# Tile 0 of a decoder layer goes ahead of tile 1, with queries, scores and choices as jobs per tile and head

## The chip, the cores and the metric

One core of one Trainium2 chip runs the kernel. The metric is the device time of one execution in microseconds (us); lower is better. Engines are named as in the profile: PE is TensorE, DVE is VectorE, ACT is ScalarE, POOL is GpSimd and SP is SyncE. SP and POOL issue all transfers.

## The reference, cut to what matters

Two layers work on 256 tokens of width 1024. Each has a token mixer (a convolution group, an RWKV-7 group, a native-sparse-attention group) and then a PEER expert mixer:

```python
cs = jax.nn.silu(c)
for l in range(DEPTH):                                   # 2
    sh1, sc1, g1, sh2, sc2, g2 = split(cs @ ada_w[l] + ada_b[l], 6)
    h = _rmsnorm(x, norm1_g[l]) * (1.0 + sc1) + sh1
    p_conv, p_rwkv, p_q, p_kv, p_gate = split(h @ w_in[l])
    mix = concatenate([conv(p_conv), rwkv(p_rwkv), nsa(p_q, p_kv, p_gate)])
    x = x + g1 * (mix @ w_out[l])
    h2 = _rmsnorm(x, norm2_g[l]) * (1.0 + sc2) + sh2
    x = x + g2 * _peer(h2, ...)
return _rmsnorm(x, final_g)

def _peer(h, wq, k1, k2, u, v):                          # per token, 8 heads
    q = h @ wq
    s1, s2 = q[..., :half] @ k1.T, q[..., half:] @ k2.T   # 128 keys each
    v1, i1 = top_k(s1, 16); v2, i2 = top_k(s2, 16)
    sc, ci = top_k(v1[:, None] + v2[None, :], 16)        # 16 experts of 16384
    e = i1[ci // 16] * 128 + i2[ci % 16]
    act = gelu(u[e] . h) * softmax(sc)
    return sum over heads and choices of act * v[e]
```

Every token takes 8 x 16 rows of `u` and as many of `v`, of 4 KB each. That is 537 MB over the two layers and all tokens.

## The kernel before, in words

The 256 tokens are two tiles of 128. All engine programs are written out by hand, with semaphores between them. A table `SCHEDULE` (line 1811) is walked by the programs of PE, ACT and DVE alike, each taking from it the parts that are its own, and it sets the order of the matrix inversion (`level`, `join`), the recurrence (`solve`, `chunk`, `update`), the attention (`attend`, `turn`, 16 units, 8 of tile 0 and then 8 of tile 1) and some of the modulation (`mod`, `reduce`). After the table ends, the layer goes on in plain code.

A layer has these stages. (1) The first four chunks of `ada_w` become shift and scale of the first norm, spread over all partitions as rows of width 1024 (`modulation`, lines 1286 to 1305; DVE weights and sums most of a chunk in `reduce_chunk`, lines 840 to 851). (2) `w_in` is multiplied in six chunks (line 1323), with the convolution on DVE beside it (line 887). (3) Compression, pair products and the inversion. (4) Solve, recurrence and the attention of tile 1. (5) The output projection of both tiles (line 1665), each followed by `x` plus its part, norm and transposes. (6) The experts.

In the expert stage, 32 groups of 8 (token tile x one choice of one head) are worked through; groups 0 to 15 are tile 0 and 16 to 31 tile 1, two groups to a head. For each entry of a group POOL gathers 128 rows of `u` and 128 rows of `v` (line 507, one indirect transfer each of 512 KB). Both rings have 8 places (`RING`). DVE multiplies a `u` row with its token and sums (line 1223), ACT takes gelu and makes a diagonal matrix (line 785), and PE adds diagonal x `v` into PSUM (line 1716). POOL gathers `u` of group g and `v` of group g - 1 in turns: a `u` place is free once DVE has used it, a `v` place once PE has. Ahead of a group POOL copies its indices (line 513), for which it waits on `choice_ready`.

Which experts are taken is found by a query product (`queries`, line 1676, both tiles and one head at a time), a product with the keys (`key_scores`, line 1701) and `choose(t, h)` on DVE (line 1170), which waits for the scores. On PE the scores of head h + 2 and the queries of head h + 3 stand between the two groups of head h (lines 1748 to 1754); on DVE `choose(0, h + 1)` stands ahead of the first group of head h and `choose(1, h)` ahead of the second (lines 1249 to 1256). All four banks 4 to 7 hold scores.

SP loads weights in the order of `CHUNKS` through two places of a ring, six chunks of `ada_w` and the first of `peer_wq` through two more places (`wearly`).

## Time and profile before

| | us |
|---|---|
| median of 3 runs (2231.84 to 2247.47) | 2239.51 |
| the profiled execution | 2232.37 |
| its span | 2230.6 |

Mean granted clock 0.949 of full speed. The two layers look alike. In the span of the first, the `w_in` products begin at 49.5 us, the solve at 246.2, the output projection at 297.6, the first gather at 347.3, DVE's first expert product at 360.9, and PE ends the sums at 1111.2. In the second the first expert product starts at 1466.9 and the sums end at 2217.0. A row of a timeline gives start and length in us, engine and line, the operation and what it wrote and read, the count, and in brackets how long the engine stood idle before it and what released it.

### The profile page before, as it was taken

The numbers are of one execution on the slowest core, as the hardware profiler recorded it, in microseconds if no ns is written. First come the engines' busy times: TensorE is split into PE (matmuls) and PEld (weight loads), VectorE is DVE, ScalarE is ACT, GpSimd is POOL, SyncE is SP. The second block draws the span as 40 slices with busy tenths as digits, with TensorE's granted clock in tenths as the row PEclk, the third lists the DMA queues.
The fourth block names the chain that finished last, engine by engine and source line by source line (L and its number), as shares of the span: only waits on it lengthen the run. The fifth ranks groups of instructions, "written<-read, shape, count | busy, mean of one in ns | idle before, by whom it ended". The sixth has DMA issues, their size and how long they took to land. (4 is left out here: it accounts for less than half of the span.)

```text
span 2230.6 us, 20941 instructions
## 1 busy us (share of the span) xinstructions
PE 1727.7 (77%) x5841; PEld 917.8 (41%) x5841; DVE 1325.4 (59%) x3030; ACT 445.0 (20%) x1028; POOL 1171.4 (53%) x1196
## 2 busy tenths in 40 slices
PE   5999986788776677667779999868887666776776
PEld 3887654344322222222248876534433222222222
DVE  4945558788885444444359555577788754444443
ACT  1132231212122111111111332211222211111111
POOL 2000005777777777777520000067777777777774
PEclk9978998999999999999979799989999999999999
DMA  8650237999999999999887402479999999999997
GB/s 307 241 197 1 76 109 265 336 364 355 346 365 345 348 390 371 352 360 367 299 318 252 156 1 79 151 266 358 351 349 361 361 349 355 365 367 364 366 364 272
DMA packets 210027, 646.66 MB, mean 290 GB/s; under 512 B 19012, under 2 KB 30624, under 8 KB 209952
## 3 DMA queue, kind: packets, MB, share of 16 engines
q0 software_dynamic: 147456, 536.94, 65.1%
q1 hardware_dynamic: 62496, 108.78, 13.9%
q8 instruction: 40, 0.66, 0.1%
q14 instruction: 35, 0.29, 0.0%
HBM read 644.59 MB, written 1.05 MB: 289 GB/s over the span
## 5 line engine op out<-in xcount | busy, mean ns | idle before, releaser
L1716 PE MATMUL bank<-scratch,nsa 128*128 128x512 f32 x2048 | 1017.4, 627 | 409.9 <-DMA scratch<-in_peer_v_dram,idx_cur 349.9
L1223 DVE CUSTOM_DVE_ANT_0 scratch<-scratch,tok 128x1024 f32<-128x1024 f32 x512 | 616.4, 1224 | 501.1 <-DMA scratch<-in_peer_u_dram,idx_cur 497.3
L1716 PEld LDWEIGHTS bank<-scratch,nsa 128*128 128x128 f32 x2048 | 364.6, 195 | 1053.5 <-issue 506.6
L507 POOL DMA_INDIRECT scratch<-in_peer_v_dram,idx_cur x512 | 576.5, 1126 | 156.1 <-issue 135.1
L507 POOL DMA_INDIRECT scratch<-in_peer_u_dram,idx_cur x512 | 548.2, 1071 | 208.3 <-issue 116.0
L785 ACT ACTIVATE nsa<-ident,act_w 128x128 f32<-128x128 f32 x512 | 205.4, 401 | 1081.8 <-PE bank L1716 1054.5
L513 POOL COPY idx_cur<-idx_all 128x8 int32 (+1 forms) x64 | 20.3, 317 | 647.1 <-DVEq L1206 646.8
L1323 PE MATMUL bank<-hT,wring 128*128 128x256 f32 x640 | 144.1, 388 | 0.2 <-DMA wring<-in_w_in_dram 0.2
L1323 PEld LDWEIGHTS bank<-hT,wring 128*128 128x128 f32 x640 | 124.7, 195 | 18.9 <-issue 1.0
L1293 PE MATMUL bank<-wring,cT 128*128 128x512 f32 x72 | 40.5, 697 | 30.2 <-DMA wring<-in_ada_w_dram 30.2
L1665 PE MATMUL bank<-wring,mixT 128*128 128x512 f32 x128 | 56.3, 595 | 5.4 <-DVE mixT L1122 3.7
L1461 PE MATMUL bank<-scratch 128*128 128x128 f32 x448 | 57.3, 287 | 0.6 <-DVE scratch L1032 0.6
L1689 PE MATMUL bank<-hT,wring 128*128 128x256 f32 x256 | 56.6, 379 | 0.0
L1461 PEld LDWEIGHTS bank<-scratch 128*128 128x128 f32 x448 | 54.6, 201 | 2.4 <-issue 2.4
L1689 PEld LDWEIGHTS bank<-hT,wring 128*128 128x128 f32 x256 | 48.1, 191 | 6.2
L692 ACT ACTIVATE tok<-bank,stat 128x128 f32<-128x128 f32 (+1 forms) x64 | 26.4, 416 | 111.7 <-DVE stat L1082 111.7
L887 DVE SCALAR_TENSOR_TENSOR conv<-conv,cols_p 128x256 f32<-128x256 f32 x120 | 47.7, 478 | 0.0
L846 DVE SCALAR_TENSOR_TENSOR tok<-scratch,cT,tok 128x512 f32<-128x512 f32 x56 | 42.1, 752 | 2.0
L779 ACT ACTIVATE gel<-hid 128x8 f32<-128x8 f32 x64 | 13.4, 209 | 147.4 <-DVE hid L1223 147.3
L1223 DVE DVE_READ_ACCUMULATOR2_ANT hid<- 128x1 f32 x512 | 42.0, 82 | 0.0
L1570 PE MATMUL bank<-nsa 64*128 64x256 f32 (+1 forms) x128 | 39.9, 393 | 0.0
L1082 DVE TENSOR_REDUCE stat<-bank 128x2 f32<-128x256 f32 (+1 forms) x32 | 17.8, 557 | 36.7 <-PE bank L1572 36.4
(314 smaller groups left out, 1574.6 us busy)
## 6 DMA issues: line engine op xcount, KB each, us to landing
wring<-in_ada_w_dram SPq DMA_DIRECT2D x24, 1024.0 KB, 7.4
scratch<-in_ada_w_dram SPq DMA_DIRECT2D x24, 1024.0 KB, 10.6
wring<-in_w_in_dram SPq DMA_DIRECT2D x20, 1024.0 KB, 7.3
wring<-in_w_out_dram SPq DMA_DIRECT2D x8, 1024.0 KB, 6.2
wring<-in_peer_wq_dram SPq DMA_DIRECT2D x8, 1024.0 KB, 6.3
scratch<-in_peer_u_dram,idx_cur POOLq DMA_INDIRECT x512, 6.2
scratch<-in_peer_v_dram,idx_cur POOLq DMA_INDIRECT x512, 6.2
scratch<-in_peer_wq_dram SPq DMA_DIRECT2D x4, 1024.0 KB, 7.1
```

The source lines that it names most:

```text
L507: pool.indirect_dma_start(ring[:, k, :], None, table, bass.IndirectOffsetOnAxis(ap=at, axis=0)).then_inc(landed[k], 16)
L785: act.activation(diag[k % 2], ident[:, :], ACT.Copy, scale=act_w[:, b * GROUP + k:b * GROUP + k + 1])\
L846: ins = stt(out=total, in0=weights(i, k), scalar=cT[:, k:k + 1], in1=total, op0=ALU.mult, op1=ALU.add)
L887: ins = stt(out=cval[:, i, :], in0=win, scalar=col(row), in1=cval[:, i, :], op0=ALU.mult, op1=ALU.add)
L1223: dve.tensor_tensor_reduce(out=row, in0=row, in1=tok3[:, t, :], scale=1.0, scalar=0.0, op0=ALU.mult, op1=ALU.add, accum_out=hid[:, b * GRO ...
L1293: ins = mm(to[:, :], cT[:, k:k + 1].to_broadcast([P, P]), weights(i, k), start=(k == 0), stop=False)
L1323: ins = mm(bank[n % 4][:, i * SEQ:(i + 1) * SEQ], weights(ch, k)[:, cols], hT3[:, k, :], start=(k == 0), stop=(k == KC - 1))
L1461: ins = mm(bank[b + j][:, (u % 4) * P:(u % 4 + 1) * P], lhs[:, u, :], rhs[:, u, :] if rhs is not None else ident[:, :], start=True, stop=True)
L1570: mm(bank[k % 2][:, b * n:(b + 1) * n], qT[rows, h // 2, t * P:(t + 1) * P], keys[rows, h // 4, 0:n], start=True, stop=False, skip_group_c ...
L1665: ins = mm(bank[n - B_OUT][:, :], mix3[:, k, t * P:(t + 1) * P], weights(CH_OUT + i, k), start=(k == 4), stop=(k == 3))
L1689: ins = mm(bank[2 + h % 2][:, j * SEQ + t0:j * SEQ + t1], weights(CH_PEER + h // 2, k)[:, c0:c0 + P], hT3[:, k, t0:t1], start=(k == 0), st ...
L1716: ins = mm(bank[2 * t + c][:, :], diag[k % 2], v_ring[:, k, c * 512:(c + 1) * 512], start=False, stop=False, skip_group_check=True)
```

## The change

- `SCHEDULE` now runs to the end of the layer. Tile 0's output projection, norm, first query, scores and choice stand in it ahead of the last units of tile 1's attention, and tile 1's output projection stands ahead of experts group 0. Tile 1's addition and norm (`add`, `norm`, `columns`) stand between groups 0 and 1.
- A query, its scores and its choice are one job for one tile and one head (`JOBS`). There is one bank for queries (7) and one for scores (6). From head 1 on a job's parts stand round one group: `query`, `experts`, `score`, `choose`.
- Shift and scale of both norms are kept as columns (`affine`), one number per feature and partition; they are applied as the transposed normalised tile is copied out of PSUM. `u` products for tile t then need `h2` in token order, which PE transposes back (`back`).
- Chunks 4 to 11 of `ada_w` and the first of `peer_wq` pass through one place (`side`, two halves), and DVE sums all eight parts of them; of the first four PE does two parts in place of three.
- The norm of the convolution group moves forward into the `w_in` stage.
- `fetch_indices`, the gathers, `RING` and the order of groups on POOL are as before, save for a first wait on `y_psum`.

**PE around the first groups of the expert stage.** L1716 is the expert products of groups (16 to a group), L1697 scores, L1689 queries. Before:

```order
L1716 MATMUL bank<-scratch,nsa 128x512 x16
L1697 MATMUL bank<-conv,nsa 128x128 x4
L1689 MATMUL bank<-hT,wring 128x256 x16
L1716 MATMUL bank<-scratch,nsa 128x512 x32
L1697 MATMUL bank<-conv,nsa 128x128 x4
L1689 MATMUL bank<-hT,wring 128x256 x16
L1716 MATMUL bank<-scratch,nsa 128x512 x32
```

The first sixteen are group 0. The scores behind them are those of head 2, and the next are those of head 3, behind group 2. Now, from the query of head 2 for tile 0 on (L1783 expert products, L1765 scores, L1754 queries):

```order
L1754 MATMUL bank<-hT,wring 128x128 x16
L1783 MATMUL bank<-scratch,nsa 128x512 x16
L1765 MATMUL bank<-conv,side_total 128x128 x2
L1783 MATMUL bank<-scratch,nsa 128x512 x16
L1754 MATMUL bank<-hT,wring 128x128 x16
L1783 MATMUL bank<-scratch,nsa 128x512 x16
L1765 MATMUL bank<-conv,side_total 128x128 x2
L1754 MATMUL bank<-hT,side 128x128 x16
L1783 MATMUL bank<-scratch,nsa 128x512 x16
L1765 MATMUL bank<-conv,side_total 128x128 x2
```

These are groups 2, 3, 4 and 5. Scores follow groups 2, 4 and 5, and each is that of the job whose query stands just ahead of the group.

**DVE at the end of group 2.** L1274 is the product with one `u` row, L1282 the weighting, L1209 the first step of a choice:

```order
L1274 ISA scratch,nsa<-scratch,tok 128x1024 [waits u_landed6]
L1274 ISA nsa 128x1
L1274 ISA scratch,nsa<-scratch,tok 128x1024 [waits u_landed7]
L1274 ISA nsa 128x1
L1282 TENSOR_TENSOR nsa<-nsa,wexp 128x8 [waits v_used,gel_ready]
L1209 MAX conv<-bank 128x8 [waits keys_scored]
L1210 MAX_INDEX conv<-conv,bank 128x8 [waits dve_steps]
L1211 MATCH_REPLACE work<-conv,bank 128x128
```

The choice that follows DVE's part of group 2 waits for the scores that follow PE's part of group 2. The next `u` product stands behind the whole choice.

**PE ahead of the first choice.** Before, from the output projection (L1665) on; L1281 transposes a tile, L1673 the keys:

```order
L1665 MATMUL bank<-wring,mixT 128x512 x24
L1281 MATMUL bank<-ident,tok 128x128 x8
L1673 MATMUL bank<-ident,conv 128x128 x2
L1665 MATMUL bank<-wring,mixT 128x512 x8
L1689 MATMUL bank<-hT,scratch 128x128 x16
L1281 MATMUL bank<-ident,tok 128x128 x8
```

Now, the output projection being L1728 (tile 0 alone), L1704 to L1711 the group norm, L1386 and L1389 a modulation and L1352 the transposes:

```order
L1728 MATMUL bank<-wring,mixT 128x512 x8
L1705 MATMUL bank<-work,heads_mean 128x256
L1728 MATMUL bank<-wring,mixT 128x512 x8
L1711 MATMUL bank<-work,heads_mean 128x256
L1386 MATMUL bank<-side_total,stat 128x512
L1389 MATMUL bank<-brow,ident 128x128 x4
L1352 MATMUL bank<-ident,tok 128x128 x8
L1664 MATMUL bank<-nsa 128x256
```

Tile 1's half of the projection has gone from here to a place ahead of group 0, behind four units of attention.

The diff, cut:

```diff
-CHUNKS = ([("ada_w", i, 1) for i in (2, 3, 0, 1)]
+CHUNKS = ([("ada_w", i, 1) for i in (2, 0, 3, 1)]
           + [("w_in", i, 3 if i == 4 else 2) for i in W_IN_ORDER]
           + [("compression", 0, 1)]
-          + [("ada_w", i, 1) for i in range(4, 12)]
+          + [("ada_w", i, 0) for i in range(4, 12)]
...
+SIDE_AFTER = {CH_IN: (0,), CH_IN + 2: (1,), CH_IN + 4: (2,), CH_CMP: (3,), CH_OUT + 1: (4, 5, 6, 7, 8)}
+SIDE_CHUNKS = [*range(CH_MOD, CH_MOD + 8), CH_PEER]
...
-K_PE = 3
-N_COPIED = B_CMP + 8
-
-
+K_PE = 2
...
+                    pool.wait_ge(y_psum, T)
...
-                            if g == 0 and k == 4:
-
-                                pool.wait_ge(streamed, B_PEER + 2)
-                                pool.sem_inc(turns["pool"], 1)
...
+                    def shift_and_scale(i, ks):
+
+                        at = 16 * i
+                        sc, sh = (slice(at + o + ks.start, at + o + ks.stop) for o in (8, 0))
+                        gains = slice(32 + 8 * i + ks.start, 32 + 8 * i + ks.stop)
+                        s.then(tt(affine[:, sc], affine[:, sc], bias_c[:, sc], ALU.add))
+                        s.did(tt(affine[:, sc], affine[:, sc], bias_c[:, gains], ALU.mult))
+                        s.did(tt(affine[:, sh], affine[:, sh], bias_c[:, sh], ALU.add))
+                        s.wait()
+                        dve.sem_inc(affine_ready, 1)
...
-                    def choose(t, h):
-
-                        first = t == 0 and h == 0
-                        dve.wait_ge(keys0_scored if first else keys_scored, h + 1)
+                    def choose(n):
+
+                        t, h = JOBS[n]
+                        dve.wait_ge(keys_scored, n + 1)
...
+                        done = [JOBS[m] for m in range(n + 1)]
                         if t == 0:
                             dve.sem_inc(choice_ready, TOPK // GROUP)
-
-                    def normalise(nth, heads):
-
-                        n = heads.stop - heads.start
-                        w = wexp[:, heads.start * TOPK:heads.stop * TOPK].rearrange("p (h k) -> p h k", h=n)
-                        sums = stat[:, 72:72 + n]
-                        dve.wait_ge(wexp_exp, nth)
+                        if (t, h) == (0, PEER_HEADS - 1) and any(j[0] for j in done):
+                            dve.sem_inc(choice_ready, TOPK // GROUP * sum(j[0] for j in done))
+                        elif t and (0, PEER_HEADS - 1) in done:
+                            dve.sem_inc(choice_ready, TOPK // GROUP)
...
-                    for h in range(PEER_HEADS):
-                        if h < PEER_HEADS - 1:
-                            choose(0, h + 1)
-                        experts(2 * h, 0, 0)
-                        choose(1, h)
...
+                        elif part == "choose":
+                            choose(i)
+                        elif part == "weights":
+                            normalise(i)
+                        elif part == "experts":
+                            experts(i)
...
+                    def query(n):
+                        t, h = JOBS[n]
+                        i = CH_PEER + h // 2
+                        if n == 0:
+                            pe.wait_ge(kT_ready, 1)
+                            pe.wait_ge(mod_copied, 8)
+                        else:
+
+                            pe.wait_ge(q_ready, n)
+                        chunk_wait(pe, i)
+                        pe.wait_ge(hT_ready, 2 * T + 2 * t + 2)
+                        for j in range(2):
+                            c0 = (h % 2) * 256 + j * P
+                            for k in range(KC):
+                                ins = mm(bank[7][:, j * P:(j + 1) * P], weights(i, k)[:, c0:c0 + P], hT4[:, t, k, :],
+                                         start=(k == 0), stop=(k == KC - 1))
+                        ins.then_inc(q_psum, 1)
+
+                    def score(n):
+                        pe.wait_ge(q_ready, n + 1)
+                        if n == 0:
+                            pe.wait_ge(gn_inv, T + 1)
+                        else:
+                            pe.wait_ge(picked, n)
+                        for i in range(2):
+                            ins = mm(bank[6][:, i * P:(i + 1) * P], peer_q[n % 2][:, i, :], peer_kT[:, i, :],
+                                     start=True, stop=True)
+                        ins.then_inc(keys_scored, 1)
...
-                        experts(2 * h, 0)
-                        if h + 2 < PEER_HEADS:
-                            key_scores(h + 2)
-                        if h + 3 < PEER_HEADS:
-                            queries(h + 3)
-                        experts(2 * h + 1, 0)
...
+SCHEDULE += [("level", 5), ("turn", 10), ("mod", 4), ("join", 5), ("reduce", 6), ("solve", 0), ("attend", 11),
+             ("mod", 5), ("chunk", 0), ("turn", 11), ("update", 0), ("mod", 6), ("chunk", 1), ("update", 1),
+             ("y", 0), ("mean", 0), ("chunk", 2), ("affine", 0), ("variance", 0), ("attend", 12), ("update", 2),
+             ("keys", 0), ("scaled", 0), ("chunk", 3), ("turn", 12), ("update", 3), ("y", 1), ("out_nsa", 0),
+             ("mean", 1), ("out", 0), ("reduce", 7), ("variance", 1), ("scaled", 1), ("mod", 7), ("add", 0),
+             ("norm", 0), ("attend", 13), ("columns", 0), ("turn", 13), ("query", 0), ("attend", 14), ("score", 0),
+             ("back", 0), ("choose", 0), ("turn", 14), ("attend", 15), ("weights", 0), ("turn", 15), ("query", 1),
+             ("attend", 16), ("turn", 16), ("score", 1), ("attend", 17), ("choose", 1), ("out_nsa", 1), ("out", 1),
+             ("weights", 1), ("experts", 0), ("add", 1), ("norm", 1), ("columns", 1), ("experts", 1), ("back", 1)]
+JOBS = [(0, 0), (0, 1)]
+
+
+def job(t, h):
+    JOBS.append((t, h))
+    return len(JOBS) - 1
+
+
+for _h in range(1, 8):
+    _n = []
+    if _h < 7:
+        _n.append(job(0, _h + 1))
+        SCHEDULE += [("query", _n[0]), ("experts", 2 * _h), ("score", _n[0]), ("choose", _n[0])]
+    else:
+        SCHEDULE += [("experts", 2 * _h)]
+    if _h >= 2:
+        _n.append(job(1, _h - 2))
+        SCHEDULE += [("query", _n[-1]), ("experts", 2 * _h + 1), ("score", _n[-1]), ("choose", _n[-1])]
+    else:
+        SCHEDULE += [("experts", 2 * _h + 1)]
+    SCHEDULE += [("weights", _m) for _m in _n]
+SCHEDULE += [("experts", 16), ("finish", 0)]
+for _g in range(17, 32):
+    if _g in (18, 21):
+        _m = job(1, 6 + (_g == 21))
+        SCHEDULE += [("query", _m), ("experts", _g), ("score", _m), ("choose", _m), ("weights", _m)]
+    else:
+        SCHEDULE += [("experts", _g)]
+SCHEDULE += [("finish", 1)]
...
```

## Rows read from the trace of the kernel before

**Rows 1.** The page: busy times of the engines, and two lines of the forty slices.

```profile
PE 1727.7 (77%) x5841; PEld 917.8 (41%) x5841; DVE 1325.4 (59%) x3030; ACT 445.0 (20%) x1028; POOL 1171.4 (53%) x1196
...
DMA  8650237999999999999887402479999999999997
GB/s 307 241 197 1 76 109 265 336 364 355 346 365 345 348 390 371 352 360 367 299 318 252 156 1 79 151 266 358 351 349 361 361 349 355 365 367 364 366 364 272
```

**Rows 2.** The page, costliest groups: what POOL's index copy waited for.

```profile
L513 POOL COPY idx_cur<-idx_all 128x8 int32 (+1 forms) x64 | 20.3, 317 | 647.1 <-DVEq L1206 646.8
```

**Rows 3.** Windows: length, busy PE, PEld, DVE, ACT, POOL (instructions), clock, DMA share, GB/s.

```profile
159.80:165.00 5.20, 5.20 (x21) 3.55 (x20) 0.97 (x4) 0.60 (x1) 0.00 (x0) 0.70 0.00 0
175.30:181.30 6.00, 6.00 (x22) 4.09 (x21) 0.69 (x1) 0.60 (x1) 0.00 (x0) 0.61 0.01 3
200.00:250.00 50.00, 50.00 (x364) 40.29 (x362) 27.80 (x64) 18.13 (x53) 0.00 (x0) 1.00 0.00 1
371.00:395.00 24.00, 17.65 (x37) 6.62 (x38) 18.59 (x54) 6.56 (x14) 18.48 (x17) 0.93 0.91 321
600.00:1000.00 400.00, 274.95 (x563) 96.64 (x561) 211.68 (x449) 67.70 (x165) 304.36 (x293) 0.98 0.97 359
```

**Rows 4.** Groups by line, 600 to 1000 us: count, busy, mean ns, idle before.

```profile
L1223 DVE CUSTOM_DVE_ANT_0 scratch<-scratch,tok 128x1024 f32<-128x1024 f32 x140 | 169.9, 1225 | 174.4 <-DMA scratch<-in_peer_u_dram,idx_cur 173.7 <-DVE idx_all L1204 0.6
```

**Rows 5.** Timeline of DVE, layer 0: start, length, line, names, [idle before].

```profile
336.27 0.29 DVE L1164 MAX8 work<-bank 128x8 f32<-128x128 f32 x1
...
360.91 1.23 DVE L1223 CUSTOM_DVE_ANT_0 scratch<-scratch,tok 128x1024 f32<-128x1024 f32 x1 [0.20 <-DVE idx_all L1204]
...
395.65 0.30 DVE L1164 MAX8 work<-bank 128x8 f32<-128x128 f32 x1 [2.41 <-PE bank L1697]
...
405.64 1.23 DVE L1223 CUSTOM_DVE_ANT_0 scratch<-scratch,tok 128x1024 f32<-128x1024 f32 x1 [0.19 <-DVE idx_all L1204]
```

**Rows 6.** Timeline of PE, layer 0: first and last diagonal products of group 0.

```profile
371.21 3.61 PE L1716 MATMUL bank<-scratch,nsa 128*128 128x512 f32 x4 [13.68 <-ACT nsa L785]
...
392.69 1.96 PE L1716 MATMUL bank<-scratch,nsa 128*128 128x512 f32 x4 [1.75 <-DMA scratch<-in_peer_v_dram,idx_cur]
```

**Rows 7.** Timeline of POOL, layer 0: gathers at the start of the expert stage.

```profile
351.21 0.94 POOL L507 DMA_INDIRECT scratch<-in_peer_u_dram,idx_cur  x1 [0.30 <-issue]
352.46 0.93 POOL L507 DMA_INDIRECT scratch<-in_peer_u_dram,idx_cur  x1 [0.30 <-issue]
...
362.96 1.16 POOL L507 DMA_INDIRECT scratch<-in_peer_u_dram,idx_cur  x1 [5.60 <-DVE hid L1223]
...
387.15 0.94 POOL L507 DMA_INDIRECT scratch<-in_peer_v_dram,idx_cur  x1 [0.30 <-issue]
```

**Rows 8.** Timeline of DVE, layer 1: the same place as Rows 5.

```profile
1466.86 1.23 DVE L1223 CUSTOM_DVE_ANT_0 scratch<-scratch,tok 128x1024 f32<-128x1024 f32 x1 [0.19 <-DVE idx_all L1204]
...
1500.95 0.30 DVE L1164 MAX8 work<-bank 128x8 f32<-128x128 f32 x1 [2.24 <-PE bank L1697]
...
1510.86 1.23 DVE L1223 CUSTOM_DVE_ANT_0 scratch<-scratch,tok 128x1024 f32<-128x1024 f32 x1 [0.19 <-DVE idx_all L1204]
```

**Rows 9.** Timeline of PE, layer 0: four places of the dense stages.

```profile
49.48 57.50 PE L1323 MATMUL bank<-hT,wring 128*128 128x256 f32 x256
...
252.46 1.94 PE L1293 MATMUL bank<-wring,cT 128*128 128x512 f32 x4
...
328.40 3.73 PE L1689 MATMUL bank<-hT,scratch 128*128 128x128 f32 x32
...
341.27 7.07 PE L1689 MATMUL bank<-hT,scratch 128*128 128x256 f32 x32
```

**Rows 10.** Timeline of DVE, layer 0: a normalisation, a reduction, tile 1's normalisation.

```profile
40.00 1.28 DVE L830 SCALAR_TENSOR_TENSOR tok<-x_sb,stat,mod 128x1024 f32<-128x1024 f32 x1
...
57.45 5.48 DVE L846 SCALAR_TENSOR_TENSOR tok<-scratch,cT,tok 128x512 f32<-128x512 f32 x7
...
331.93 1.28 DVE L830 SCALAR_TENSOR_TENSOR tok<-x_sb,stat,mod 128x1024 f32<-128x1024 f32 x1 [0.34 <-ACT stat L553]
```

942 lines of the change are left out of this document (496 added, 446 removed).

## The prediction

> **What bounds the kernel now.** I read the page first. No engine is busy throughout: PE has 77% and DVE 59%, but the transfers are busy 0.9 and more in 24 of the 40 slices, at some 360 GB/s in nearly all of these [rows 1]. They are the expert stages. Between them lie two stretches with a share down to 0, where PE is busy all the time, as from 200 to 250 us [rows 3]. So the kernel is two things twice over: a dense part in which PE and the chains on it set the pace and no expert row can be fetched, and an expert part that runs at the pace of the gathers. In 600 to 1000 us the transfers are busy 0.97, PE 275 of 400 us and DVE 212 [rows 3], and DVE's 140 products with `u` rows waited 173.7 us for `u` rows and for nothing else of note [rows 4]. That gives the pace of a group: 400 / (140 / 8) = **22.9 us**. POOL waited 646.8 us, in two pieces, for the first choice of a layer [rows 2]. While it lasts, no expert row is fetched.
>
> The third thing to read is where a choice waits. At 395.65 DVE starts a choice after 2.41 us of waiting for PE's scores [rows 5], and in layer 1 after 2.24 us [rows 8]. These scores stand on PE behind group 0, while DVE has already done group 1. PE lags DVE, since `v` of a group is gathered in turns with `u` of the next. Before, the choice comes one group of DVE's later than the group that its scores stand behind, so this lag costs 2.4 us.
>
> **The change, part by part.** The sum is made against the profiled execution, 2232.4 us, of which 2230.6 are the span; the median of the runs is 2239.5, 7.1 us higher.
>
> *1. Scores behind a group, and the choice behind the same group on DVE.* The order of PE and DVE in the section on the change shows it: choice n waits for scores that stand behind PE's part of group g, and DVE's group g + 1 stands behind choice n. PE's part of g needs the eight `v` rows of g, whose gathers alternate with those of `u` of g + 1. After these sixteen gathers both rings are full or unissued: the next `u` place is free only when DVE works on g + 1, and the next `v` gather stands behind that on POOL. So the transfers run dry while PE ends, scores, and DVE chooses. The length of such a group is in the trace of before, because its first group runs just so. DVE starts group 0 at 360.91 with all of its `u` rows landed; POOL issues from 362.96 to 387.15 the sixteen gathers [rows 7]; PE ends group 0 at 392.69 + 1.96 = 394.65 [rows 6]; the choice starts at 395.65; DVE's next group after it starts at 405.64 [rows 5]. From 360.91 to 405.64 is 44.7 us. In layer 1 the same is 1510.86 - 1466.86 = 44.0 us [rows 8]. DVE did another choice and another group within this time, which do not lengthen it, since it waited for PE at the end.
>
> That is the upper end. The lower: 2.05 us from DVE's start to the first gather, fifteen more at the fastest spacing in the rows, 352.46 - 351.21 = 1.25 us, so 18.8; 5.5 us from the last issue to PE's start on it (392.69 - 387.15); 2.0 on PE; 1.0 to the choice; 10.0 for the choice: 39.3 us. At the steady pace (22.9 / 16 = 1.43 us a gather) the fifteen take 21.5 and the sum is 42.0. I take 43.3, between that and the measured 44.0 to 44.7, nearest the rows that are the thing itself. Against a plain group that is 43.3 - 22.9 = **+20.4 us** (16.4 to 21.8).
>
> How many: scores follow groups 2, 4 to 13, 15, 18 and 21, which is 14 in a layer (16 jobs less the two ahead of group 0). 14 x 20.4 = **+285.6 us**. In the other groups nothing changes: they start with landed rows and then run at 22.9.
>
> *2. Tile 1's norm between groups 0 and 1.* The transposes of tile 1 stand on PE behind group 0, ACT's squares behind its diagonals of group 0, and DVE needs both before `columns` and group 1. So group 0 is of the same sort: 33.7 us to PE's end, then about 5.0 (squares and root 1.9, half a normalisation 0.6, which is half of 1.28 [rows 10], transposes 1.0, column copies and hops 1.5) and 38.7 - 22.9 = **+15.8 us** (11 to 18). DVE's addition for tile 1 lies beside the gathers and costs nothing.
>
> *3. The earlier start.* Ahead of the first `u` product I count, for layer 0:
> the first stage, where DVE's wide products with gain, scale and shift go (1.28 and 1.23 us for each tile, on the path from 40.0 to 46.6 [rows 10]) and PE's twelve wide products become narrow, -6; four modulations in the two stretches in which PE is busy for nothing else from 159.80 and from 175.30 on [rows 3], -11.2; what of them and of the convolution's norm enters the `w_in` stage, where PE runs without a pause [rows 9], +6; the single `side` place, behind whose fourth sum (0.5 + 5.5 us [rows 10]) PE's transposes now stand, +5; three such sums inside the inversion, each longer than PE's next items, less two modulations, +3. So the solve comes 3 us earlier.
> From the solve to the first `u` product: wide products of `mod` 5.9 us (1.94 is the first of four pieces [rows 9]), half the query work of two heads 3.7 + 3.5 [rows 9], and tile 1's addition, norm and transposes, from the end of the projection at 328.4 [rows 9] to the first choice at 336.3 [rows 5], 7.9, leave it: -21. New waits, above all PE's for DVE between tile 0's projection and its transposes: +4. Together **-20 us** (-35 to +5; it could be a loss if DVE's sums hold up the inversion more than I think). The first gather itself comes some 25 us earlier, but only eight rows fit the ring until DVE begins, so it is DVE's beginning that counts.
>
> *4. The rest.* Choices cost the same on DVE, one by one; weights per job are three short instructions of about 0.2 us; queries of 128 columns beside the gathers are hidden, and would cost 3.7 us each if they stood on the path. If the transfers run dry, the three chunks of `peer_wq` load in these gaps, within the bounds.
>
> Sum per layer 285.6 + 15.8 - 20 = 281.4; twice, 562.8; 2232.4 + 562.8 = 2795 profiled, and with the 7 us to the median **2800 us**. All low ends together give 2232.4 + 2 x (229.6 + 11 - 35) = 2644, all high ones 2232.4 + 2 x (305.2 + 18 + 5) = 2889.
>
> **The rivals.**
> *A. The clock adds to it.* PE's first product of group 0, after 13.68 us of idleness, took 3.61 us in place of 1.96 [rows 6], and the mean clock from 371 to 395 was 0.93 of full speed [rows 3]. If PE stayed at 1.2 GHz through each such group, eight diagonals would take 8 x 3.6 = 28.9 us from 10.3 us after DVE's start, ending at 39.2 in place of 33.7: +5.5, so 28 x 5.5 = 154 and 2954 us. Against it: only the first product was slow, and the others waited for `v` rows, so that a slow clock early is made up. The Trainium skill (TensorE: Matmul & The Clock Gate, HAM oscillation) says that a kernel which waits for transfers between its tiles falls back to the low clock in each of them; the rows show that for one product of the group only.
> *B. Only the choice is unhidden.* If gathers for the next group could go on until the choice starts, just the choice's 10.0 us would be lost: 14 x 10 + 15.8 - 20 = 136 per layer, 2504 us. Against it: both rings hold eight, and the sixteenth gather was issued at 387.15, before PE's end.
> *C. It gets faster.* If the scores came when DVE wants them, as before, each job would wait 2.4 us or less, which the transfers cover, and the norm of tile 1 too; the start's 20 us twice would be left: 2192 us. It decides if PE's part of g ends no more than one DVE group after DVE's. For it: this holds in the order before [rows 5]. Against it: the rows of the order put scores and choice round the same group.
> *D. Tile 0's path is no shorter* (DVE's eighth sum and the two short group norms hold it up): term 3 is +5, and 2850 us; it lies in the range.
>
> **How the numbers follow.** The forecast with D 0.83, A 0.06, B 0.06, C 0.04, between them 0.01. The range 2670 to 2890 leaves out B, C, A and the outermost combination of the low ends, about 2 in 10. A measurement of this kernel can tell about 1% from no change: faster 0.04, within 1% 0.01, slower 0.95.
>
> **What would show each step.** In the profile of the changed kernel DVE's first step of a choice (L1209) should have waited about 20 us each for PE, 28 times, some 550 us in all, and POOL's gathers much for DVE. The DMA line should fall from 9 to about 5 or 6 tenths in the first three fifths of an expert stage and return to 9 behind group 21. PE's last product of a group to DVE's next group: 11 to 13 us. The first `u` product should start near 341 us. The forecast is wrong if the choices wait less than 15 us each, or if the gathers go on beneath them.

## The result and the profile after

The changed kernel takes **2845.6 us** (median of four runs, 2836.1 to 2851.6) beside 2235.7 for the kernel before on the same chip (four runs): a ratio of **1.272, 95% interval 1.265 to 1.279**. The forecast was 2800 us with a range of 2670 to 2890, and slower. The profiled execution has a span of 2846.3 us against 2230.6, so 615.7 us are to be found.

First the page of the changed kernel (tenths of 40 slices: the share of the transfers; beside [rows 1]), and then its waits, summed by engine and line: us in all, times, longest.

```profile
DMA  7541277654645696699875313874645546976997
...
POOL nsa L514 <- DVEq L1251: 808.3, 12, 313.6
DVE conv L1209 <- PE bank L1765: 622.2, 32, 25.6
...
POOL scratch L508 <- DVE nsa L1274: 406.9, 26, 23.2
...
DVE nsa L1282 <- ACT nsa L776: 86.7, 64, 8.0
```

The transfers, 0.9 and more in most slices of the kernel before, are at 4 to 6 tenths in the first part of an expert stage and come back to 9 at its end. DVE's first step of a choice (L1209) waited 622.2 us for PE's scores, 608.1 of it in the 28 places behind a group, 17.0 to 25.6 us each; the other four waits belong to the two choices ahead of group 0. POOL's gathers waited 406.9 us for DVE to free `u` places in 26 pieces of up to 23.2 us, and its index copy 808.3 us for a choice in place of 646.8 [rows 2].

One group in the middle of such a stretch, layer 0, in timelines of DVE, POOL and PE (start, length, line, names, [idle before <- what ended it]):

```profile
534.14 1.23 DVE L1274 CUSTOM_DVE_ANT_0 scratch<-scratch,tok 128x1024 f32<-128x1024 f32 x1 [0.54 <-DVE idx_all L1248]
...
567.17 0.30 DVE L1209 MAX8 conv<-bank 128x8 f32<-128x128 f32 x1 [23.22 <-PE bank L1765]
...
578.10 1.22 DVE L1274 CUSTOM_DVE_ANT_0 scratch<-scratch,tok 128x1024 f32<-128x1024 f32 x1
...
536.20 1.15 POOL L508 DMA_INDIRECT scratch<-in_peer_u_dram,nsa  x1 [2.09 <-DVE nsa L1274]
537.65 1.96 POOL L508 DMA_INDIRECT scratch<-in_peer_v_dram,nsa  x1 [0.30 <-issue]
...
544.50 0.94 POOL L508 DMA_INDIRECT scratch<-in_peer_u_dram,nsa  x1 [0.30 <-issue]
...
558.17 0.94 POOL L508 DMA_INDIRECT scratch<-in_peer_v_dram,nsa  x1 [0.30 <-issue]
...
580.14 1.16 POOL L508 DMA_INDIRECT scratch<-in_peer_u_dram,nsa  x1 [20.82 <-DVE nsa L1274]
...
544.44 3.78 PE L1783 MATMUL bank<-scratch,nsa 128*128 128x512 f32 x4 [16.84 <-ACT nsa L782]
...
564.74 1.95 PE L1783 MATMUL bank<-scratch,nsa 128*128 128x512 f32 x4 [0.55 <-DMA scratch<-in_peer_v_dram,nsa]
566.53 0.61 PE L1765 MATMUL bank<-conv,side_total 128*128 128x128 f32 x4
```

DVE begins the group at 534.14. Its first used `u` row lets POOL issue again 2.06 us later; fifteen more gathers take 21.97 us (to 558.17); 6.57 us later PE begins its last product (564.74), 1.79 later the scores (566.53), 0.64 later DVE has them (567.17), and 10.93 later the choice and the weights are done and the next group begins (578.10). The sum is 43.96 us. Behind the gather of 558.17 POOL waits 20.82 us for DVE and issues the next at 580.14. PE's last seven products had each waited only for their `v` row.

Where the whole time went can be read from four rows of each kernel: DVE's first `u` product of groups 0 and 31 in both layers. For the kernel before the starts of group 0 are in [rows 5, 8]; here are its two of group 31, then the four of the changed kernel.

```profile
1074.11 1.23 DVE L1223 CUSTOM_DVE_ANT_0 scratch<-scratch,tok 128x1024 f32<-128x1024 f32 x1 [2.32 <-DMA scratch<-in_peer_u_dram,idx_cur]
...
2180.25 1.23 DVE L1223 CUSTOM_DVE_ANT_0 scratch<-scratch,tok 128x1024 f32<-128x1024 f32 x1 [1.02 <-DMA scratch<-in_peer_u_dram,idx_cur]
...
356.58 1.22 DVE L1274 CUSTOM_DVE_ANT_0 scratch<-scratch,tok 128x1024 f32<-128x1024 f32 x1
...
1377.81 1.23 DVE L1274 CUSTOM_DVE_ANT_0 scratch<-scratch,tok 128x1024 f32<-128x1024 f32 x1 [1.69 <-DMA scratch<-in_peer_u_dram,nsa]
...
1769.71 1.22 DVE L1274 CUSTOM_DVE_ANT_0 scratch<-scratch,tok 128x1024 f32<-128x1024 f32 x1
...
2795.57 1.23 DVE L1274 CUSTOM_DVE_ANT_0 scratch<-scratch,tok 128x1024 f32<-128x1024 f32 x1 [1.83 <-DMA scratch<-in_peer_u_dram,nsa]
```

| stretch | before | after | difference |
|---|---|---|---|
| to the first `u` product, layer 0 | 360.9 | 356.6 | -4.3 |
| group 0 to group 31, layer 0 | 713.2 | 1021.2 | +308.0 |
| group 31 to the first `u` product of layer 1 | 392.8 | 391.9 | -0.9 |
| group 0 to group 31, layer 1 | 713.4 | 1025.9 | +312.5 |

That is 615.3 of the 615.7 us. All of it is in the expert stages, and the dense parts give back hardly anything. The start of every group's first `u` product in layer 0, worked out from the same timeline, gives the length of each group in turn (us from one group's start to the next's, groups 0 to 30):

```
before  19.3 25.4 22.1 27.1 20.3 26.8 19.8 27.3 19.7 27.1 19.6 27.6 20.2 16.8 32.4 15.6
        26.9 21.0 23.0 20.2 23.8 21.6 21.7 23.7 23.1 25.5 24.6 21.6 22.9 23.0 23.4
after   45.6  9.7 55.8 10.4 56.1 44.0 42.6 44.3 42.4 46.4 43.0 44.4 42.1 43.1  9.7 58.3
        12.3 21.2 58.3  9.7 24.1 58.2  9.7 25.2 26.4 22.6 24.0 24.6 22.7 21.6 22.8
```

Groups 4 to 13, ten jobs in a row, and the short one behind them take 458.1 us against 257.6: 20.05 us for each job.

### The profile page after: what moved, and what is told of

Read it like the earlier page. It is cut to its first block and busy times, and to the rows that moved or that the text cites. A ratio compares the mean times of both kernels' runs of the same rounds, so it can differ in the third digit from the quotient of the medians.

```text
span 2846.3 us, 21591 instructions
## 1 busy us (share of the span) xinstructions
PE 1804.1 (63%) x6365; PEld 992.8 (35%) x6365; DVE 1333.0 (47%) x3144; ACT 480.9 (17%) x1112; POOL 1210.3 (43%) x1196
## 5 line engine op out<-in xcount | busy, mean ns | idle before, releaser
L1783 PE MATMUL bank<-scratch,nsa 128*128 128x512 f32 x2048 | 1077.0, 655 | 917.1 <-ACT nsa L782 563.0
L1783 PEld LDWEIGHTS bank<-scratch,nsa 128*128 128x128 f32 x2048 | 378.1, 204 | 1590.5 <-ACT nsa L782 987.1
L508 POOL DMA_INDIRECT scratch<-in_peer_u_dram,nsa x512 | 562.0, 1098 | 583.8 <-DVE nsa L1274 405.4
L1274 DVE CUSTOM_DVE_ANT_0 scratch<-scratch,tok 128x1024 f32<-128x1024 f32 x512 | 609.7, 1223 | 413.4 <-DMA scratch<-in_peer_u_dram,nsa 409.8
L508 POOL DMA_INDIRECT scratch<-in_peer_v_dram,nsa x512 | 594.4, 1161 | 156.1 <-issue 145.4
L514 POOL COPY nsa<-idx_all 128x8 int32 (+1 forms) x64 | 24.6, 385 | 847.0 <-DVEq L1251 808.3
L782 ACT ACTIVATE nsa<-ident,nsa 128x128 f32<-128x128 f32 x512 | 201.0, 400 | 992.9 <-PE bank L1783 970.7
L1209 DVE MAX8 conv<-bank 128x8 f32<-128x128 f32 x64 | 18.5, 290 | 622.2 <-PE bank L1765 622.2
L1413 PE MATMUL bank<-hT,wring 128*128 128x256 f32 x640 | 145.0, 389 | 2.5 <-DMA wring<-in_w_in_dram 2.5
L897 DVE SCALAR_TENSOR_TENSOR side_total<-side,stat,side_total 128x512 f32<-128x512 f32 x112 | 84.2, 752 | 6.1 <-DMA side<-in_ada_w_dram 0.5
L776 ACT ACTIVATE nsa<-nsa 128x8 f32<-128x8 f32 x64 | 13.3, 207 | 422.3 <-DVE nsa L1274 422.3
L1728 PE MATMUL bank<-wring,mixT 128*128 128x512 f32 x128 | 59.1, 619 | 1.4 <-ACT mixT L733 1.4
L1754 PE MATMUL bank<-hT,wring 128*128 128x128 f32 x512 | 59.8, 275 | 0.0
L1754 PEld LDWEIGHTS bank<-hT,wring 128*128 128x128 f32 x512 | 58.8, 192 | 1.9 <-issue 1.9
L1282 DVE TENSOR_TENSOR nsa<-nsa,wexp 128x8 f32<-128x8 f32 x64 | 10.7, 167 | 86.7 <-ACT nsa L776 86.7
L1367 PE MATMUL bank<-stat,wring 128*128 128x1 f32 x192 | 41.4, 344 | 7.4 <-DVE wring L897 7.4
## 6 DMA issues: line engine op xcount, KB each, us to landing
wring<-in_peer_wq_dram SPq DMA_DIRECT2D x8, 1024.0 KB, 14.6
```

What stands on the lines that cost most here:

```text
L508: pool.indirect_dma_start(ring[:, k, :], None, table, bass.IndirectOffsetOnAxis(ap=at, axis=0)).then_inc(landed[k], 16)
L782: act.activation(diag[k % 2], ident[:, :], ACT.Copy, scale=act_w[:, b * GROUP + k:b * GROUP + k + 1])\
L897: ins = stt(out=total, in0=weights(i, k), scalar=cT[:, k:k + 1], in1=total, op0=ALU.mult, op1=ALU.add)
L1274: dve.tensor_tensor_reduce(out=row, in0=row, in1=tok3[:, t, :], scale=1.0, scalar=0.0, op0=ALU.mult, op1=ALU.add, accum_out=hid[:, b * GRO ...
L1367: ins = mm(to[:, q:q + 1], w[:, q * P:(q + 1) * P], c, start=start, stop=stop, skip_group_check=True)
L1413: ins = mm(by_tile(bank[n % 4], i), weights(ch, k)[:, cols], hT4[:, :, k, :], start=(k == 0), stop=(k == KC - 1))
```

## The experiments

Each kernel was compared with the kernel before on the same chip; its median stood there between 2229 and 2238 us. "The changed kernel" is 2846 us throughout, measured where the kernel before took 2235.7, so that a difference between two versions of under some 20 us is safer read from the ratios. Times of single groups and stages are of the profiled execution of each kernel.

**1. Scores ahead of the group (e1).** In all 14 places of a layer:

```diff
-    SCHEDULE += [("query", n), ("experts", g), ("score", n), ("choose", n)]
+    SCHEDULE += [("query", n), ("score", n), ("experts", g), ("choose", n)]
```

> The changed kernel, with one thing moved: in all 14 places of a layer the scores of a job stand on PE ahead of the group of experts, and the choice stays behind the same group on DVE. Theory (the choice waits for scores that stand behind PE's part of the same group, and the transfers run dry meanwhile, 43.7 us a group against 22.9): 2 x 14 x 20.8 = 582 us go, and about 2264 us are left, with DVE's waits for scores at 3 us or less; group 0 stays long (45.6 us), since tile 1's norm is where it was. Rival 1 (the time is in the work itself: twice as many query and score products on PE, and two choices in place of one on DVE): nothing of the work goes, so 2800 us or more. Rival 2 (only the choice's 10 us are unhidden, wherever the scores stand): 2 x 14 x 10 = 280 us stay, about 2550 us.

Measured: **2402.1 us**, ratio 1.079 (1.075 to 1.084). 443.5 us go with one move, so the scores' place is the cause of most of the loss, and neither the additional work (rival 1) nor the choice alone (rival 2 expected 2550) is. But the theory expected 2264: the move gave 15.8 us for each of 28 places, not 20.8, and 138 us stayed.

**2. The same for tile 1's jobs alone (e4).**

> The changed kernel, with the scores ahead of the group for the jobs of tile 1 alone: 8 of the 14 places in a layer (behind groups 5, 7, 9, 11, 13, 15, 18 and 21). Theory: each place stands for itself, so 2 x 8 x 20.8 = 333 us go: 2513 us (2480 to 2545). Rival 4 (a pair of serial groups in a row is needed for the rings to stay empty, or one serial group spoils the next one): clearly off the line, 2400 us if a single serial group between plain ones costs little, or 2650 us if it costs as much as two.

Measured: **2615.6 us**, ratio 1.174 (1.169 to 1.180): 230 us for 16 places, 14.4 each. This lies outside the theory's 2480 to 2545 and nearer to rival 4's 2650, because the theory's price was too high here as in e1: at e1's 15.8 a place it would be 2592. So the number of places sets the time nearly in proportion, at a price below 20.8. In the groups' starts the serial ones keep their 42 to 43 us, and those with the scores ahead take 30 to 32 in place of 23: again a second loss of its own.

**3. Tile 1's addition and norm ahead of group 0 (e2).**

```diff
-  ("weights", 1), ("experts", 0), ("add", 1), ("norm", 1), ("columns", 1), ("experts", 1), ...
+  ("weights", 1), ("add", 1), ("norm", 1), ("experts", 0), ("columns", 1), ("experts", 1), ...
```

> The changed kernel, with tile 1's addition and norm (DVE, ACT and PE's transposes) ahead of group 0 and its columns still behind it; scores as in the changed kernel. Theory: group 0 no longer waits for PE's transposes behind its last v product, so the 22.7 us that it takes too long go, and DVE's addition and norm of about 5.5 us and a wait for tile 1's projection of up to 6 come on the path ahead of the first u product: -22.7 + 5.5 to 11.5 = -11 to -17 us a layer, 2812 to 2824 us. Rival (the long group 0 has another cause, such as the first gathers or both rings being filled): the same 2846 us or a loss of 10 to 20 us.

Measured: **2807.4 us**, ratio 1.264 (1.257 to 1.271), 38 us less than the changed kernel. Groups 0 and 1 together take 33 us in place of 55.3, and the first `u` product of layer 0 is at 364.3 in place of 356.6: -22 and +8 in layer 0, the theory's two numbers. The groups behind take another 11 to 12 us less in each layer, which no run explains; the total came out 5 us below the theory's interval.

**4. Both (e3).**

> The changed kernel with both moves: scores ahead of the group in all 14 places, tile 1's addition and norm ahead of group 0. Theory: both gains add, 2264 - 22 to 34 = 2230 to 2242 us, which is the kernel before within 1%, since of the earlier start only 4.3 us a layer were seen in the changed kernel and these are spent on the norm. Rival 1 (the work itself costs the time): over 2750 us. Rival 3 (once the scores are there in time, the long group 0 is absorbed by the transfers): the same as with the scores alone.

Measured: **2367.4 us**, ratio 1.064 (1.060 to 1.068). The two add (35 us between this and e1), but 2230 to 2242 was expected, and some 130 us stay as in e1. Its waits on DVE, and one place at which they arise (DVE, then ACT, then PE):

```profile
DVE nsa L1282 <- ACT nsa L776: 153.8, 64, 8.5
...
DVE stat L1262 <- ACT wexp L770: 78.2, 16, 6.7
...
463.56 1.23 DVE L1274 CUSTOM_DVE_ANT_0 scratch<-scratch,tok 128x1024 f32<-128x1024 f32 x1 [1.69 <-DMA scratch<-in_peer_u_dram,nsa]
...
471.12 0.17 DVE L1282 TENSOR_TENSOR nsa<-nsa,wexp 128x8 f32<-128x8 f32 x1 [6.33 <-ACT nsa L776]
...
470.49 0.38 ACT L764 ACTIVATE side_total<-bank 128x256 f32<-128x256 f32 x1 [9.33 <-PE bank L1754]
470.77 0.20 ACT L776 ACTIVATE nsa<-nsa 128x8 f32<-128x8 f32 x1
...
464.93 1.95 PE L1783 MATMUL bank<-scratch,nsa 128*128 128x512 f32 x4 [0.97 <-DMA scratch<-in_peer_v_dram,nsa]
466.72 3.73 PE L1754 MATMUL bank<-hT,wring 128*128 128x128 f32 x32
470.93 0.71 PE L1765 MATMUL bank<-conv,side_total 128*128 128x128 f32 x4 [0.47 <-ACT side_total L764]
```

DVE's eighth `u` product of the group ends at 464.8. It then waits 6.33 us for ACT's gelu (L776), and gelu stands on ACT behind the copy of the next query (L764), which waited 9.33 us for PE's query products, and these stand behind PE's part of the group before (last product 464.93). So once the scores no longer wait for PE's group, the query does, and by way of ACT's order it stops DVE in another place. The gelu wait is 153.8 us in all, against 28.2 in the kernel before; the weights' wait for their exponentials is 78.2, where the changed kernel shows none.

**5. Only ACT's order (f3).** From here on the list has two parts for a group: "dots" (DVE's `u` products, ACT's gelu) and "products" (PE's `v` products, ACT's diagonals). On e3:

```diff
-  ("query", n), ("score", n), ("experts", g), ("choose", n)
+  ("dots", g), ("query", n), ("score", n), ("products", g), ("choose", n)
```

> The version with scores and norm ahead (2367 us), with one more move on ACT alone: the copy of a query stands behind the gelu of the same group in place of ahead of it; PE and DVE keep their order. In that version DVE waits 153.8 us in all for gelu (28.2 in the kernel before), and 2367 us is 137 us over what the first theory gave. Theory 2 (the link behind this wait is PE: query n stands behind PE's part of group g-1, and the copy, the scores and the choice all wait for it, so DVE waits for PE's lag whatever stands first on ACT): the gelu wait falls to about 28 us and the choices wait 4 to 7 us each for scores instead; 2367 us, 2345 to 2395. Rival (only ACT's order is at fault, PE's scores would be there in time): the gelu wait goes and nothing comes for it, 2240 us.

Measured: **2374.2 us**, ratio 1.061 (1.055 to 1.066). The same time, with the wait in another place:

```profile
DVE conv L1214 <- PE bank L1770: 151.9, 32, 9.5
...
DVE nsa L1287 <- ACT nsa L776: 32.8, 64, 3.9
```

Gelu is down to 32.8 us, and the choices (now L1214) wait 151.9 us for scores: 32 waits, 4.7 us each. Theory 2 stands; the rival, that ACT's order alone is at fault, falls.

**6. The query one group ahead (f2).** On the last, with the weights one group behind their choice:

```diff
-  ("dots", g), ("query", n), ("score", n), ("products", g), ("choose", n)
+  ("dots", g-1), ("query", n), ("products", g-1), ("choose", n-1), ("score", n), ("dots", g), ...
```

> As the last, and each query stands on PE one group further ahead (behind group g-2, its copy behind the gelu of group g-1, scores behind PE's group g-1), as in the kernel before; the weights of a job stand one group behind its choice on DVE. Theory 2: scores then wait only for PE's lag behind the group g-1, as before, so gelu waits are 28 us in all, score waits 2 to 3 us each, weights wait for nothing: the 137 us go, 2230 us (2215 to 2255), the kernel before within 1%. Rival (the rest is in the work itself, 30 query and score blocks in place of 16 and one choice at a time): 2340 us or more.

Measured: **2273.0 us**, ratio 1.017 (1.011 to 1.022); its score waits, and below them those of the kernel before, are

```profile
DVE conv L1214 <- PE bank L1770: 72.5, 30, 6.7
...
DVE work L1164 <- PE bank L1697: 26.9, 12, 4.3
```

101 us go against f3 and 94 against e3, of the 137 that the theory had. Two things were moved at once, the query and the weights, and both waits fall: the choices' for scores from 151.9 to 72.5 us, the weights' for their exponentials from 79.7 (f3) to nothing, so that neither has a price of its own. What is left is no longer a misplaced step: 72.5 us in 30 waits are 2.4 each, beside 26.9 in 12, 2.2 each, in the kernel before, where one product of scores served two choices. The result is 18 us over the interval of the theory, and the runs of this kernel spread over 28 us.

**7. Tile 1's norm behind DVE's group 0 and ahead of PE's (f1).**

```diff
-  ("add", 1), ("norm", 1), ("dots", 0), ("products", 0), ("columns", 1), ("dots", 1), ...
+  ("dots", 0), ("add", 1), ("norm", 1), ("columns", 1), ("products", 0), ("dots", 1), ...
```

> As the last, with tile 1's addition, norm and columns behind DVE's u products of group 0, and the transposes of the norm ahead of PE's v products of group 0 (in the changed kernel they stand behind them). Theory: DVE begins group 0 some 8 us earlier than with the norm ahead of it, the norm takes the place in which the rings fill again, and PE's v products, which wait for v rows anyway, start 8 to 10 us later and catch up: 6 to 9 us a layer, 2212 to 2218 us, which would be about 1% faster than the kernel before. Rival (the delay on PE comes back as a wait of the first choice for scores, or of group 1 for its gelu): the same as the last or slower.

Measured: **2251.2 us** (ten runs), ratio 1.008 (1.005 to 1.011): 22 us less than f2, as the theory had it by kind, but 33 us over its interval and not faster than the kernel before. In the profiled execution, at 2236.5 us the fastest of the ten, the first `u` product is at 347.8 in layer 0, 13 us ahead of the kernel before; in layer 1 the dense part is 2 us shorter, and each expert stage takes 8 to 10 us more.

**8. Jobs earlier in the stage (g1).** On f1, tile 1's jobs at groups 3, 5, 7, 9, 11, 13, 14 and 15, the sum of tile 0 behind group 18:

> As the version with tile 1's norm behind DVE's u products (2251 us), with tile 1's eight jobs at groups 3, 5, 7, 9, 11, 13, 14 and 15 in place of 5 to 15, 18 and 21, and the sum of tile 0 added two groups later, behind group 18. In that version DVE's nine groups from 15 on take 208.7 us against 197.5 in the kernel before, where no choice stands behind 18 and 21. Theory: of these 11 us a layer most go, 2230 to 2238 us, the kernel before within 0.5%, since the start of layer 0 is 13 us earlier but that of layer 1 only 2. Rival (more choices in a row wait for PE's scores and stop the transfers earlier in the stage): the same 2251 us or more.

Measured: **2247.3 us** (twelve runs), ratio 1.009 (1.006 to 1.012): the same as f1 within the intervals, so the rival holds and the theory does not. The long groups at 15, 18 and 21 do vanish from the starts (34.8, 32.9 and 32.9 us become 23.6, 25.1 and 22.9), and the others grow by as much: group 0 to group 31 takes 724.0 us against 721.7 in layer 0 and 733.4 against 723.8 in layer 1. What these 10 us a layer are is open.

**9. Dummy products in the dense part (d2).**

```diff
+  if i >= CH_IN:
+      for r in range(8):
+          mm(to[:, (r % 4) * P:(r % 4 + 1) * P], ident, ident, start=True, stop=True)
   pe.wait_ge(w_reduced, nth_reduced(i))
```

> The changed kernel, with eight products of 128x128 columns that nobody reads ahead of PE's wait in each of the 8 late modulations (2.2 us each at full clock, 17.6 us a layer). They test the granted clock in the dense part: from 184 to 250 us it was 0.87 in the changed kernel and 0.97 before, from 300 to 360 us 0.80 and 1.00, with PE idle more often. If the lower clock took back what the removed modulations gave, the clock rises to 0.9 or more in these stretches and the first u product starts no later than 356.6 us, in spite of 17.6 us more work: 2830 to 2846 us. Rival (the clock is no cause; the products cost what does not fall into idle time, 5 to 12 us a layer): the first u product at 362 to 369 us and 2856 to 2870 us.

Measured: **2834.7 us** (two runs), ratio 1.267 (1.258 to 1.275), first `u` product at 356.45, where the changed kernel has 356.58; in layer 1 the dense part takes 392.2 us against 391.9. In the sum the eight places of 2 us cost nothing. The clock rose less than expected. Windows (length, busy us of PE with instructions, clock, share of the transfers, GB/s) of the kernel before, of the changed one and of this:

```profile
134.70:184.20 49.50, 45.67 (x250) 0.66 0.22 81
184.20:250.00 65.80, 65.22 (x462) 0.97 0.00 1
...
134.70:184.20 49.50, 40.26 (x243) 0.59 0.48 173
184.20:250.00 65.80, 60.87 (x386) 0.87 0.20 65
...
134.70:184.20 49.50, 43.93 (x286) 0.67 0.49 173
184.20:250.00 65.80, 60.16 (x391) 0.89 0.20 65
```

From 134.7 to 184.2 us the clock is 0.67 with the dummies and 0.59 without. In the inversion it is 0.89 and 0.87, where 0.97 stood before. By stages the sum is made of gains and losses: from the compression to the inversion this kernel takes 44.4 us in both layers against 47.1 and 48.2, in spite of the dummies there, and the inversion takes 69.7 and 69.6 against 67.8 and 68.3, longer by about one place. So theory and rival each hold in part: in the first of these stretches the kernel with the dummies is the faster one, in the inversion they cost nearly their length. How much is the clock and how much idle time that the dummies fill, this run does not part.

**10. Shorter sums in the inversion (d1).** In three of the late modulation chunks, five rows of each sum left out:

```diff
-  ks = range(1, KC)
+  ks = (3, 4) if side_n in (4, 5, 6) else range(1, KC)
```

> The changed kernel with the sums of the three late modulation chunks that stand in the inversion cut from 8 instructions of DVE to 3 each (the other rows are left out, so these modulations are not the reference's): 15 instructions of 0.69 us, 10.3 us less on DVE. In the changed kernel the solve starts at 250.7 us, 4.5 us later than before, and the inversion begins 1.3 us earlier. If these sums hold PE's inversion up, the solve starts at 243 to 246 us, the first u product at about 351 us, and the time is 2832 to 2838 us. Rival (they fit between PE's items, and the inversion is longer for the clock, 0.87 in place of 0.97): the solve at 249 to 252 us, 2842 to 2850 us.

Measured: **2806.2 us** (two runs), ratio 1.258 (1.249 to 1.267). The first `u` product is at 339.65, 16.9 us earlier than in the changed kernel, and in layer 1 the dense part is 14.4 us shorter. The total lies 26 us below the theory's interval. PE's first product of the solve and the window of the inversion, in the changed kernel and here:

```profile
250.71 1.55 PE L1587 MATMUL bank<-scratch 128*128 128x64 f32 x12 [0.78 <-DVE scratch L1155]
182.95:250.71 67.76, 62.12 (x390) 0.86 0.19 63
...
236.14 2.00 PE L1587 MATMUL bank<-scratch 128*128 128x64 f32 x16 [0.78 <-DVE scratch L1155]
177.09:236.14 59.05, 58.26 (x391) 0.91 0.20 72
```

The solve is 14.6 us earlier, more than the theory's 5 to 8. But it is not all the sums', as a comparison with kernels shows whose code is the same up to the solve, and with the kernel before (times in layer 0, us; the clock is that from the beginning of the inversion to that of the solve):

| kernel | inversion begins | solve begins | between | clock between |
|---|---|---|---|---|
| changed | 182.95 | 250.71 | 67.8 | 0.86 |
| g1 | 182.35 | 250.39 | 68.0 | 0.86 |
| f3 | 182.01 | 249.72 | 67.7 | 0.86 |
| e1 | 178.24 | 245.28 | 67.0 | 0.87 |
| e3 | 180.77 | 244.72 | 64.0 | 0.94 |
| f1 | 181.16 | 245.05 | 63.9 | 0.94 |
| d1, sums short | 177.09 | 236.14 | 59.1 | 0.91 |
| before | 184.23 | 246.25 | 62.0 | 0.97 |

Of the others, f2, c1, e2 and e4 take 67.0 to 69.3 at 0.84 to 0.87. In layer 1 the changed kernel's code takes 67.8 to 69.8 at 0.84 to 0.86, but 63.9 at 0.94 in e1; d1 takes 59.8 at 0.90. The same code takes 64 or 67 to 70 us by the clock that was granted, and begins anywhere from 178.1 to 183.1. The two rows above part the two effects: PE is idle for 0.8 us in d1's inversion and for 5.6 in the changed kernel's, 4.9 us less with the short sums, for 10.3 us less on DVE, so that about half of a sum stands on the path; and PE is busy 3.9 us less for the same products, which is the clock. The other 5.9 of the 14.6 us lie ahead of the inversion, where d1's code is the changed kernel's. So theory and rival each hold in part. What decides between the two clocks is open.

**11. A warm PE in the expert stage (c1).**

```diff
   ins.then_inc(keys_scored, 1)
+  if n >= T:
+      pe.wait_ge(tok_ready, 2 * T)
+      for r in range(40):
+          mm(bank[2][:, (r % 4) * P:(r % 4 + 1) * P], ident, ident, start=True, stop=True)
```

> The changed kernel, with 40 products of 128x128 columns that nobody reads behind the scores of each of the 14 jobs, in PE's idle time while DVE chooses (11 us each at full clock, 308 us in all). Theory (a serial group is a chain of v rows, PE's last products, scores and choice; PE's clock has no part in its 43.7 us): the granted clock in the expert stages rises from 0.7 or 0.8 to 0.9 or more, and the time stays within 1% of 2846 us, 2825 to 2870. Rival A of the prediction (PE is slow in such groups because it idled, and that adds up to 5.5 us to each): 28 x 3 to 5.5 us go, 2690 to 2765 us.

Measured: **2821.5 us**, ratio 1.264 (1.257 to 1.271), 0.8% below the changed kernel, 4 us below the interval that I gave the theory, and far from rival A's. The window of 520 to 870 us, all serial groups, first in the changed kernel (columns as under 9, all engines' rows left to PE), then here:

```profile
520.00:870.00 350.00, 177.61 (x547) 0.79 0.54 192
...
520.00:870.00 350.00, 248.55 (x1194) 0.89 0.54 192
```

PE is busy 71 us longer and its clock is 0.89 in place of 0.79, and the groups 5 to 13 of layer 0 take 43.6 us each on the mean in both. The 24 us are hardly more than the noise, since the intervals of the two ratios overlap; they are not in these groups. The dummies did not make the start of a group fast: its first `v` product still took 3.78 us in most groups, as in the changed kernel. So this run alone does not refute rival A. The rows of the changed kernel do: in the group shown above the first product is slow (3.78 us at 544.44) and the second in part (2.54), the other six take 1.95 each, and all but the first waited only for their `v` row, so that the slow start is made up. The clock is low because PE waits, and costs these groups nothing. The Trainium skill (TensorE: Matmul & The Clock Gate, HAM oscillation) says that a kernel whose PE waits for transfers between tiles falls back to the low clock in each tile. By that rule, the trace agrees on the clock (0.98 in [rows 3], 0.79 here), and groups of the same length at both clocks show that here no time hangs on it.

**12. Sums on POOL (h1).** On f1, chunks 4 to 6 summed by POOL, in place, instead of by DVE:

```diff
+  s.then(ptt(out=four, in0=four, in1=by, op=ALU.mult))     # 128x2048
+  s.then(ptt(out=two, in0=two, in1=last, op=ALU.add))      # 128x1024
+  ...
-  {1: [("reduce", 4)], 3: [("reduce", 5)]} ... ("reduce", 6)
```

> As the version with tile 1's norm behind DVE's u products (2251 us), with the sums of the late modulation chunks 4, 5 and 6 on POOL, which has nothing else to do before the first choice; DVE is rid of them whole (24 instructions, 17 us a layer), PE's order is the same. With these sums cut short on DVE by 10.3 us, the changed kernel's first u product came 16.9 us earlier in layer 0 and 14.4 in layer 1, so they stand on the path. Theory: as much or more goes here, 28 to 40 us in all: 2211 to 2223 us, faster than the kernel before (2229 to 2239 us) by 0.5 to 1%. Rival (POOL's sums, which no trace here has timed, take over 14 us a chunk, so that modulation 4, 5 or 6 stops PE in the inversion, or they slow DVE down while both work): 2240 us or more.

Measured: **2257.8 us** (six runs), ratio 1.013 (1.010 to 1.016); the first `u` product at 357.1, 9.3 us later than in f1. DVE was rid of 24 instructions and nothing was won. The theory had taken the 16.9 and 14.4 us of d1 for the sums' alone, which experiment 10 does not bear out; and from the compression to the inversion this kernel takes 53.4 and 54.4 us in the two layers, 6 more than f1. POOL and DVE around the start of the inversion, and the same DVE steps in f1:

```profile
181.95 3.60 POOL L526 TENSOR_TENSOR side<-side,stat 128x2048 f32<-128x2048 f32 x1 [0.18 <-POOL side_total L534]
...
191.22 3.62 POOL L526 TENSOR_TENSOR side<-side,stat 128x2048 f32<-128x2048 f32 x1 [0.18 <-POOL side_total L530]
...
184.29 0.42 DVE L1218 TENSOR_REDUCE stat<-bank 128x2 f32<-128x256 f32 x1 [0.47 <-PE bank L1690]
...
186.66 3.26 DVE L1154 TENSOR_TENSOR scratch<-scratch,ident 128x1024 f32<-128x1024 f32 x1
...
191.10 3.83 DVE L1212 TENSOR_SCALAR tok<-tok,stat 128x128 f32<-128x128 f32 x2
...
181.04 1.23 DVE L1135 TENSOR_TENSOR scratch<-scratch,ident 128x1024 f32<-128x1024 f32 x1
...
182.58 0.48 DVE L1193 TENSOR_SCALAR tok<-tok,stat 128x128 f32<-128x128 f32 x2
```

While POOL works on SBUF, DVE's 128x1024 product takes 3.26 us in place of 1.23, and two scalings of 128x128 take 3.83 in place of 0.48: they end at 194.9, when POOL's 3.62 us instruction ends (191.22 + 3.62). The reduction from PSUM at 184.29 takes 0.42, as in f1, though it lies within POOL's instruction of 181.95 to 185.55; so do DVE's reciprocal of 0.25 us at 169.24 and its 128x512 products with a PSUM operand, 0.69 each. The Trainium skill (SBUF — State Buffer, SBUF: two separate sides) says that POOL and those DVE instructions that have two SBUF inputs or run in a two-port mode share one pair of ports under a lock that is held for a whole instruction, so that the other one blocks. By that rule, the trace agrees for the products, which have two SBUF inputs; that the scalings ran in a two-port mode, no row shows. POOL needed 16.4 us for chunk 4 (165.4 to 181.8) and 18.9 for chunk 5, so the rival holds in both of its parts.

## Why the prediction was right, and where it was not

**Term 1, serial groups.** Right in mechanism, place and count, and in size for ten of the places. The choices waited 608 us for scores in the 28 places, 21.7 each (forecast: 20, some 550). A serial group measured 43.96 us; the forecast had 43.3, and its parts 2.05 + 21.5, 5.5, 2.0, 1.0 and 10.0, which sum to 42.0, where the rows show 2.06 + 21.97, 6.57, 1.79, 0.64 and 10.93. PE's last product to DVE's next group was to be 11 to 13 us and is 11.4 (566.69, where the product of 564.74 ends, to 578.10). Ten jobs in a row cost 20.05 us each (forecast 20.4). One step was wrong here and did no harm to the sum: in the other groups nothing was to change. A group behind a serial one takes 9.7 or 10.4 us in place of 22.9, since its rows have landed, and a serial group that does not follow another one takes 55.8 to 58.3 in place of 43.3. The pair of groups 2 and 3 comes to 66.2 us, which is the forecast's 43.3 + 22.9, and those of 18 and 21 to 68.0 and 67.9; that the two errors cancel was not foreseen. The three single jobs, at 15, 18 and 21, cost more against the kernel before: +28.1 us for groups 15 and 16, and +51.4 for 17 to 23, which hold two. Part of it is that the kernel before was faster than its pace of 22.9 there (42.5 us for two groups, 155.0 for seven); why the rest, 3 to 4 us a job, was not tried. e1 and e4 show the cause by taking it away.

**Term 2, tile 1's norm.** Groups 0 to 3 take 121.5 us against 93.9, +27.6 for the norm and one job together, where 15.8 + 20.4 = 36.2 was forecast: groups 0 and 1 are 10.6 us longer than before and not 15.8, groups 2 and 3 17.0. e2 shows the norm's place: groups 0 and 1 are 22 us shorter without it. It was right that group 0 turns serial (45.6 us); the forecast of its length was 38.7, but the group behind it then takes 9.7, since its rows have landed, and that I had not counted. Terms 1 and 2 together were to be 301.4 a layer and are 308.0 and 312.5.

**Term 3, the earlier start, is the step that failed.** Forecast -20 a layer; measured -4.3 and -0.9. In its own parts, for layer 0, by PE's times at the borders:

| part | forecast | measured |
|---|---|---|
| first stage, to the first `w_in` product (49.48 to 47.07) | -6 | -2.4 |
| `w_in` stage, to the compression (134.73 to 135.86) | +6 | +3.5 |
| to the inversion (184.23 to 182.95) | -11.2 + 5 | -2.4 |
| inversion, to the solve (246.25 to 250.71) | +3 | +5.7 |
| solve to the first `u` product (360.91 to 356.58) | -21 + 4 | -8.8 |

The largest miss, 8.2 us, is behind the solve. The new waits, "above all PE's for DVE between tile 0's projection and its transposes", were put at +4; that one alone is 7.97 us, and PE waits another 4.46 for ACT ahead of the next head's attention. These are the first two rows here; the third is PE's wait for the fourth sum ahead of the inversion, 4.39 us, where the forecast had +5:

```profile
310.08 1.97 PE L1352 MATMUL bank<-ident,tok 128*128 128x128 f32 x8 [7.97 <-DVE tok L857]
...
334.27 0.68 PE L1678 MATMUL bank<-nsa 32*64 32x128 f32 x2 [4.46 <-ACT hT L745]
...
151.68 1.87 PE L1367 MATMUL bank<-stat,side_total 128*128 128x1 f32 x8 [4.39 <-DVE side_total L897]
```

The second cause is the clock, which the forecast left out of term 3. From the compression to the inversion the changed kernel takes 47.1 us at 0.58; e1, f2 and d1, with the same code there, take 43.6 to 43.8 at 0.65, and the kernel before 49.5 at 0.66. So at like clock this stretch gives 5.7 to 5.9 us, near the forecast's 6.2, and 3.4 of that were lost to the clock. The inversion ran at 0.86 in place of 0.97, which by the table under experiment 10 is another 3.8 us; at 0.94 it is 1.9 us longer than before, so the +3 for DVE's sums was about right. The five kernels with the changed kernel's code up to group 0 or with dummies only (changed, e1, e4, c1, d2) have their first `u` product between 351.2 and 356.6, so that 4 to 10 us of the 20 came; in layer 1 their dense parts are between 10.4 us shorter than the 392.8 before and 0.2 longer. A third error is the first stage, where "narrow" was not cheap. Rows of PE in the first stage after and before, and the same narrow product at another place of the changed kernel:

```profile
37.86 3.55 PE L1367 MATMUL bank<-stat,wring 128*128 128x1 f32 x16
...
36.46 2.84 PE L1293 MATMUL bank<-wring,cT 128*128 128x512 f32 x6
...
247.09 0.95 PE L1367 MATMUL bank<-stat,side_total 128*128 128x1 f32 x8
```

Two blocks of weights, four 128x1 columns each (two records a product), take 3.55 us, three blocks as 128x512 take 2.84: 1.78 against 0.95 us for a block of 128 rows. But the form is not to blame by itself: a record takes 222 ns there and 119 at 247.09, where a block would cost 0.95. In d2 the product of 151.68, 234 ns a record at a clock of 0.50 (151 to 157 us), takes 131 at 1.00. So the narrow products of the first stage have the length of the lower level, though the window's granted clock reads 1.00 there (and 0.62 in d2, with the same 3.55 us); why is open. The outer bound of +5 for term 3 held the result, and with it the total stayed in the range: by the forecast's own terms, the gains that failed are 34.8 us of the difference and terms 1 and 2 another 17.7, which is 52.5 of the 53.1 between 2795 and the profiled execution's 2848.1.

**Term 4, the rest at nothing.** Half right. That 128-column queries are hidden held in the changed kernel, where the gelu waits were 86.7 us in all and lay within groups that were waiting anyway. It did not hold once the scores were ahead: then the query, behind PE's group, is the next thing that is late (e3, f3). Moving it and the weights together gave back 94 us of e3's, 3.4 a job (f2).

**The rivals.** A (clock) is false: PE's last product of a serial group takes 1.95 us and waited for its row, and in c1, at a clock of 0.89 in place of 0.79, these groups are no shorter. B (only the choice unhidden) is false: no gather is issued between 558.17 and 580.14. C (faster) asked that PE's part of a group end at most one DVE group behind DVE's; it does, by the rows of before, but the choice stood round the same group, as the order said. D (tile 0's path no shorter, 2850) is nearest to what came. One of its two causes is in the rows: PE's projection of tile 0 ends at 299.9, and DVE has a short group norm to do (from 300.37 on) ahead of tile 0's addition, which begins at 304.97. The eighth sum (to 299.97) ends with the projection and holds nothing up. The other causes are those under term 3.

**No version is faster than the kernel before.** With the scores, the queries and the norm each moved to where nothing waits for them, the new form is within 1% of the old one (2251 and 2247 against 2229 to 2238). What tile 0 gains by going first, in f1 13 us in layer 0 and 2 in layer 1, is spent again in expert stages that are 8 to 10 us longer. That accounts for the profiled execution of f1 (2236.5 us); the other 15 us up to its median stand in no trace.

## What to carry to other kernels

In an order that all engines follow, ask of each step that crosses engines how far the producing engine lags the consuming one, and put at least one whole group between producer and consumer; the same step one place further on cost some 20 us, 28 times, of which moving the scores alone took back 15.8. When such a wait is taken away, look for the next item behind the same engine: here the query took the place of the scores, and moving it on ACT alone only moved the wait. Work that is taken off a busy engine brings only what the next wait leaves: here 11 us of modulations made room for a wait of 4.4, and products put back into such waits cost nothing in the sum. Before an effect is priced, look at how far the same code differs between executions, 64 to 70 us for the inversion here.

## What the runs showed of the hardware that was not expected

- While POOL computes on SBUF, DVE's products of two SBUF operands and its scalings of 128x128 take as long as POOL's instruction lasts (1.23 to 3.26 us, 0.48 to 3.83), but not its reductions from PSUM (0.42) or its reciprocals (0.25).
- The other way round is in the serial group above: while DVE multiplies `u` rows, until 543.8, POOL's gathers are 2.1 us apart on the mean (536.20 to 544.50, four of them), one lasting 1.96 us; once DVE is idle they are 1.24 apart and last 0.94.
- A record of a 128x1 product took 119 to 131 ns in some places and 222 to 234 in others of the same trace (a record of 128x512 473, 6 in 2.84 us). With dummy products ahead of it one of them fell from 234 to 131, its clock rising from 0.50 to 1.00. In the first stage the length is that of the lower level while the granted clock reads 1.00.
- The granted clock of the inversion came out at 0.94 or at 0.84 to 0.87 for the same code, which took 63.9 or 67.0 to 69.8 us; from the compression to the inversion it was 0.65 in three of the kernels and 0.58 in the changed one, for 43.6 to 43.8 and 47.1 us in layer 0.
